# One-layer S5, pooling and FFN decoder step: the second norm and its weights on ScalarE, window sums by recurrence, and other orders in the opening and the loop

### Which function is being tuned?

```python
def _rmsnorm(x, g):
    y = xf * lax.rsqrt(jnp.mean(xf * xf, axis=-1, keepdims=True) + EPS)
    return y * g

# S5 mixer: u -> complex diagonal states per group of 16 channels
    h = lax.associative_scan(...)                  # h_t = a_bar h_(t-1) + b_bar u_t
    y = jnp.real(einsum('ghp,nlgp->nlgh', c, h)) + d_skip * u
    y = gelu(y); y = y * sigmoid(y @ w_glu)

# pooling mixer: trailing windows w = 2, 4, 8, 16, one per 128 channels
    means.append((end[..., sl] - start) / cnt)     # cumulative-sum means
    pooled = concatenate(means) - v
    out = einsum('nlgc,gcd->nlgd', pooled, w_pool) * pool_scale

# layer
    proj = _rmsnorm(x, norm_mix_g) @ w_in          # u = proj[:512], v = proj[512:]
    x = x + concatenate([y_s5, y_pool]) @ w_out
    h = _rmsnorm(x, norm_ffn_g)
    hup = h @ w_up                                 # 1024 x 5632
    conv = conv_b + sum(conv_w[k] * seq[:, k:k + l] for k in range(3))
    x = x + (gelu(conv[..., :DFF]) * conv[..., DFF:]) @ w_down
    y = _rmsnorm(x, norm_final_g)
```

### What does the change do?

- The second norm's gain is multiplied into w_up's rows. The weights now arrive in float32 through SyncE's queue (after three groups through GpSimd's) and ScalarE scales and casts them (scale_wup: eight 128x256 passes for each of the 22 groups). What is left of the norm, a scaling by the reciprocal root, goes from VectorE to ScalarE (normed2).
- The skip diagonal H8 is built by 32 ScalarE passes (skip_diag), and the absolute value tabsv is taken there too.
- The window sums (pool_sums) become one add and three scans, each carried on from the last block through wsum; the three-level adds go, and T2 with them.
- Opening: the correction to KB stands before the last combination to C8; u_out(1) and u_in(1) stand before the loads of x for the first norm (from 12) and of x2; w_out's load waits for u8; within_chunks(0) stands behind the transposes of block 2 and pool_map(0).
- Loop: gated(b-1) stands before the scans for b of at least 2; xadd 0 and 1 stand before pool_sums; in the last block the transposes of b-2 stand before the gate projection.

```diff
@@ -312,13 +315,15 @@
     for b in range(1, NBLK):
         if b < last:
             turns_in(b + 1, range(4))
+        if b == last:
+            turns_tr2(b - 2)
         turns_four("gl", b - 1, s_mix)
         if b < last:
             turns_in(b + 1, range(4, 8))
         if b == 1:
             turn(("tr1", "s"), s_te1, SAMP1 + 1)
             turn(("i", "s"), s_sie, 2)
-        if b >= 2:
+        if 2 <= b < last:
             turns_tr2(b - 2)
         if b + 2 <= last:
...
@@ -439,15 +444,14 @@
         e.wait_ge(s_kdo, 16)
         for j in range(T8):
             e.dma_start(out=T8s[:, j, :, :].rearrange("p g h -> p (g h)"), in_=kd_d[16 * (7 - j):16 * (7 - j) + 128, :]).then_inc(s_t8, 16)
+        u_out(1)
+        u_in(1)
         for n in range(12, 16):
             x1_load(n)
-        u_out(1)
         e.wait_ge(s_pw, 1)
         e.wait_ge(s_rd, 1)
         for t in range(4):
             x2_load(0, t)
-        u_in(1)
-        e.dma_start(out=g2B[:], in_=g2b_d).then_inc(s_g2b, 16)
         e.wait_ge(s_xn1, 12)
         e.dma_start(out=pst[:], in_=pstl_d).then_inc(s_pst, 16)
...
@@ -491,6 +495,18 @@
         for t in range(4):
             x2_store(last, t)
 
+        for f in range(3, NF):
+            for h in range(2):
+                if f == 3:
+                    e.wait_ge(s_op, 4 * NBLK)
+                    if h == 1:
+                        e.wait_ge(s_xn2, 4 * NBLK)
+                        for t in range(4):
+                            e.wait_ge(s_x2st[t], 16 * NBLK)
+                else:
+                    e.wait_ge(s_wsc, 2 * (f - 1) + h + 1)
+                e.dma_start(out=wsd[h][:], in_=w_up_d[f, :, 4 * h:4 * h + 4, :]).then_inc(s_wsd[h], 16)
+
         e.wait_ge(s_up, 4 * NF)
         e.dma_start(out=cst[:], in_=cstl_d).then_inc(s_cst, 16)
...
@@ -675,10 +691,10 @@
             norm1_tr(1, t)
         chunk_states(0)
         in_proj(1, range(8))
-        within_chunks(0)
         for t in range(4):
             norm1_tr(2, t)
         pool_map(0)
+        within_chunks(0)
         from_states(0)
 
...
@@ -686,11 +702,13 @@
             chunk_states(b)
             if b < last:
                 in_proj(b + 1, range(4))
+            if b == last:
+                norm2_tr(b - 2)
             gate_proj(b - 1)
             within_chunks(b)
             if b < last:
                 in_proj(b + 1, range(4, 8))
-            if b >= 2:
+            if 2 <= b < last:
                 norm2_tr(b - 2)
             if b == 1:
 
...
@@ -761,7 +779,7 @@
         def up(n):
             f, u = UNITS[n]
             if u == 0:
-                e.wait_ge(s_wup[f % 3], 16 * (f // 3 + 1))
+                e.wait_ge(s_wsc, 2 * f + 2)
             for gv in range(2):
                 h = 2 * n + gv
                 if before(h) is not None:
...
@@ -894,6 +912,35 @@
                 e.wait_ge(s_xn1, 17)
             e.activation(out=xn2[t][:], in_=x2[t][:], func=AF.Square, scale=1.0 / 32.0, accum_out=stat[:, c:c + 1]).then_inc(s_sq2)
 
+        def normed2(b, t):
+            e.wait_ge(s_rs2, 4 * b + t + 1)
+            e.wait_ge(s_sq2, 4 * b + t + 1)
+            c = 17 + 4 * b + t
+            e.activation(out=xn2[t][:], in_=x2[t][:], func=AF.Copy, scale=rstd[:, c:c + 1]).then_inc(s_xn2)
+
+
+        def scale_wup(f, h):
+            n = 2 * f + h
+            if f < 3:
+                i = (0, 1, 0, 1, 2, 2)[n]
+                src = wsm[i]
+                e.wait_ge(s_wsm[i], 16 * (1, 1, 2, 2, 1, 2)[n])
+                if n == 0:
+                    e.wait_ge(s_xn1, 17)
+                if n == 2:
+                    e.wait_ge(s_y1, NBLK)
+                if n == 4:
+                    e.wait_ge(s_xns, 1)
+                    e.wait_ge(s_xs2st, 16)
+            else:
+                src = wsd[h]
+                e.wait_ge(s_wsd[h], 16 * (f - 2))
+                if h == 0:
+                    e.wait_ge(s_up, 2 * unit[(f - 3, 1)] + 2)
+            for k in range(4):
+                ins = e.activation(out=w_up[f % 3][:, 4 * h + k, :], in_=src[:, k, :], func=AF.Copy, scale=V(V_G2 + 4 * h + k))
+            ins.then_inc(s_wsc)
+
         def evac_tr2(b, t):
             e.wait_ge(s_tr2, t2(b, t) + 1)
...
@@ -903,6 +950,14 @@
             if t == 3 and b in (1, 2):
                 e.activation(out=h2[b + 1][:, :, 0:2], in_=src[:, :, 126:128], func=AF.Copy)
             e.activation(out=h2[b][:, :, c0:c0 + 128], in_=src, func=AF.Copy).then_inc(s_te2)
+
+
+        def skip_diag(xs):
+            e.wait_ge(s_idb, 16)
+            for x in xs:
+                for k in range(4):
+                    ins = e.activation(out=H8[:, x, k, :], in_=identb[:], func=AF.Copy, scale=V(V_D8 + 4 * x + k))
+            ins.then_inc(s_h8)
 
         def cast_w_in(k):
...
@@ -930,8 +985,10 @@
             evac_tr1(0, t)
         for k in range(4, 8):
             cast_w_in(k)
-        e.wait_ge(s_ang, 2)
+        e.wait_ge(s_ptab, 6)
+        e.activation(out=tabsv[:], in_=tred[:], func=AF.Abs).then_inc(s_tav)
         e.activation(out=tabs[:], in_=tred[:], func=AF.Sin).then_inc(s_sin)
+        e.wait_ge(s_tav, 1)
         e.activation(out=tabc[:], in_=tabsv[:], func=AF.Sin, scale=-1.0, bias=V(V_HP)).then_inc(s_sin)
 
...
@@ -961,13 +1018,16 @@
             square1(n)
         normed1(8)
         normed1(9)
-        evac_in(1, range(8))
+        evac_in(1, range(4))
+        skip_diag(range(4))
+        evac_in(1, range(4, 8))
         evac_tr1(2, 0)
         normed1(10)
         evac_tr1(2, 1)
         normed1(11)
         evac_tr1(2, 2)
         evac_tr1(2, 3)
+        skip_diag(range(4, 8))
         evac_pool(0)
         square1(SAMP1)
...
@@ -980,6 +1040,11 @@
                 square1(n3 + 1)
             if b < last:
                 evac_in(b + 1, range(4))
+            if b >= 2:
+                normed2(b - 2, 3)
+            if b == last:
+                for t in range(4):
+                    evac_tr2(b - 2, t)
             tanh_gate(b - 1)
             if b + 2 <= last:
                 square1(n3 + 2)
...
@@ -1005,12 +1070,18 @@
                 normed1(n3 + 3)
                 evac_tr1(3, 2)
                 evac_tr1(3, 3)
+            if b == 3:
+                scale_wup(0, 0)
+                scale_wup(0, 1)
             square2(b - 1, 0)
             square2(b - 1, 1)
             gelu_y(b)
             square2(b - 1, 2)
+            normed2(b - 1, 0)
             evac_pool(b)
+            normed2(b - 1, 1)
             square2(b - 1, 3)
+            normed2(b - 1, 2)
             if b == 2:
                 e.wait_ge(s_sys, 1)
                 e.activation(out=ygS[:], in_=yS[:], func=AF.Gelu).then_inc(s_syg)
...
@@ -1018,9 +1089,16 @@
                 src = rb(("gl", "s"))[:, 0:4 * NS]
                 e.activation(out=src, in_=src, func=AF.Tanh, scale=0.5).then_inc(s_sth)
             if b == 3:
+                scale_wup(1, 0)
+                scale_wup(1, 1)
                 e.wait_ge(s_xas, 1)
                 e.wait_ge(s_tr1, 17)
                 e.activation(out=xn1[0][0:NS, :], in_=xs2[0:NS, :], func=AF.Square, scale=1.0 / 32.0, accum_out=stat[0:NS, 33:34]).then_inc(s_sqs)
+
+                normed2(b - 1, 3)
+                e.wait_ge(s_rsS, 1)
+                e.wait_ge(s_sqs, 1)
+                e.activation(out=xn1[0][0:NS, :], in_=xs2[0:NS, :], func=AF.Copy, scale=rstd[0:NS, 33:34]).then_inc(s_xns)
 
 
         def tap2(n):
...
@@ -1048,18 +1126,27 @@
         e.wait_ge(s_tr2, SAMP2 + 1)
         e.activation(out=h2[3][:, :, BT + 2:BT + 2 + NS], in_=rb(("tr2", "s")).bitcast(BF16).rearrange("p (k n) -> p k n", k=8)[:, :, 0:NS], func=AF.Copy).then_inc(s_te2)
         tanh_gate(last)
+        scale_wup(2, 0)
         gate(0)
         tap2(1)
         gate(1)
+        scale_wup(2, 1)
         for t in range(4):
             square2(last, t)
         tap2(2)
+        for t in range(4):
+            normed2(last, t)
         for t in range(4):
             evac_tr2(last, t)
         gate(2)
         for n in range(3, 2 * NF):
             tap2(n)
             gate(n)
+
+            for h in (1, 0):
+                f, u = UNITS[n - h]
+                if u == 1 and f + 3 < NF:
+                    scale_wup(f + 3, h)
         e.wait_ge(s_cx, 1)
         e.activation(out=cvX[:, 0:NF, :], in_=cvX[:, 0:NF, :], func=AF.Gelu).then_inc(s_gx)
         for j, t in enumerate(DT):
...
@@ -1107,10 +1194,6 @@
         TT(out=ang9[:], in0=ex, in1=smv(LI).unsqueeze(1).broadcast_to([128, NE, NQ]), op=ALU.mult).then_inc(o.up(s_v))
         reduce_angle(ang9[:], red9[:], abs9[:])
         TS(out=ps2, in0=V(V_PS, 4), scalar1=2.0, scalar2=None, op0=ALU.mult).then_inc(o.up(s_ps2))
-
-        e.wait_ge(s_idb, 16)
-        TT(out=H8[:].rearrange("p x k m -> p (x k) m"), in0=identb[:].unsqueeze(1).broadcast_to([128, 32, 128]),
-           in1=V(V_D8, 32).unsqueeze(2).broadcast_to([128, 32, 128]), op=ALU.mult).then_inc(o.up(s_h8))
 
         e.wait_ge(s_sin, 2)
```

(124 more changed lines are left out.)

4 lines of the change are left out of this document (removed).

### What does the profiler show before the change?

One profiled execution on the slowest core, in us unless ns is written; L12 is line 12 of the kernel. 1 busy time (PEld: TensorE's weight loads), 2 busy tenths in 40 slices (PEclk: granted clock), 3 DMA queues, 4 the chain that ended last, 5 costly groups with the idle time before them and its releaser, 6 DMA issues.

```text
span 761.4 us, 11944 instructions; the slowest of 8 cores (757.8 to 761.4 us)
## 1 busy us (share of the span) xinstructions
PE 663.8 (87%) x4397; PEld 324.3 (43%) x4464; DVE 498.4 (65%) x461; ACT 321.7 (42%) x420; POOL 205.6 (27%) x202
## 2 busy tenths in 40 slices
PE   0667549977778897999999999999999999999995
PEld 0334325444343444444444444444444444444442
DVE  4999969789796645776776776777777632222222
ACT  5896546443434534445445444444444111111111
POOL 3843200210202032454354343343333110000000
PEclk9987769999879999999999999999999999999999
DMA  8945981492564620364434433113110543333210
GB/s 252 330 107 159 163 258 30 134 220 94 152 159 140 170 83 28 60 107 84 84 56 83 84 56 56 29 29 55 29 28 1 201 146 110 111 110 114 87 73 31
DMA packets 35225, 81.97 MB, mean 108 GB/s; under 512 B 4960, under 2 KB 15056, under 8 KB 35136
## 3 DMA queue, kind: packets, MB, share of 16 engines
q1 hardware_dynamic: 26592, 61.11, 24.8%
q0 software_dynamic: 8576, 20.09, 15.8%
HBM read 79.12 MB, written 22.96 MB: 134 GB/s over the span
## 4 chain that ended last, share of the span: by engine, by line
PE 74%; DVE 12%; issue 5%; DMA 5%; ACT 2%; POOL 1%; SPq 1%; DVEq 0%; ACTq 0%; POOLq 0%
PE ps L775 40%; PE ps L814 21%; PE ps L631 6%; PE ps L560 3%; DMA um<-sb_uJ 2%; DMA sb_x1b<-x 1%; DMA sb_u<-um 1%; PE ps L619 1%; DVE sb_x L1212 1%; DVE sb_hM L1244 1%; DVE sb_pt L1147 1%; PE ps L542 1%; DVE sb_tB L1271 1%; DVE sb_Gp L1155 1%; DVE sb_pt L1187 1%
## 5 line engine op out<-in xcount | busy, mean ns | idle before, releaser
L775 PE MATMUL ps<-sb_h,sb_w_up 128*128 128x512 bf16 x1372 | 312.6, 379 | 6.0 <-DVE sb_cvt L1236 3.8
L1035 ACT ACTIVATE sb_cvt<-ps,sb_vecs 128x1024 f32<-128x1024 f32 (+1 forms) x88 | 106.0, 1204 | 167.1 <-PE ps L777 90.5
L1234 DVE SCALAR_TENSOR_TENSOR sb_cvt<-ps,sb_vecs,sb_cvt 128x1023 f32<-128x1023 f32 (+1 forms) x88 | 112.8, 1282 | 84.2 <-ACT sb_cvt L1035 84.2
L775 PEld LDWEIGHTS ps<-sb_h,sb_w_up 128*128 128x128 bf16 x1408 | 112.7, 97 | 129.3 <-issue 5.0
L1509 POOL TENSOR_TENSOR sb_actT<-sb_cvt 128x1024 bf16<-128x1024 f32 (+1 forms) x44 | 103.5, 2353 | 205.9 <-DVE sb_cvt L1236 186.1
L814 PE MATMUL ps<-sb_w_dn,sb_actT 128*128 128x512 bf16 x689 | 151.2, 379 | 0.9 <-issue 0.2
L1236 DVE SCALAR_TENSOR_TENSOR sb_cvt<-ps,sb_vecs,sb_cvt 128x1022 f32<-128x1022 f32 x88 | 112.8, 1282 | 9.2
L814 PEld LDWEIGHTS ps<-sb_w_dn,sb_actT 128*128 128x128 bf16 x704 | 68.7, 98 | 83.2 <-issue 0.4
L1417 POOL TENSOR_SCALAR sb_stae<-sb_stat 128x1 f32<-128x1 f32 (+2 forms) x43 | 16.5, 383 | 314.0 <-ACT sb_yo L1070 143.0
L1070 ACT ACTIVATE sb_yo<-sb_xd 128x1024 f32<-128x1024 f32 (+1 forms) x17 | 18.0, 1057 | 129.9 <-DVE sb_xd L1403 129.9
L1403 DVE TENSOR_TENSOR sb_xd<-sb_xd,ps 128x1024 f32<-128x1024 f32 (+1 forms) x17 | 20.7, 1220 | 64.5 <-PE ps L814 64.5
(11 more groups left out here) (218 smaller groups left out, 605.5 us busy)
## 6 DMA issues: line engine op xcount, KB each, us to landing
...
```

The costliest lines, as they stand in the source:

```text
L775: ins = e.matmul(o[:, i * 512:(i + 1) * 512], lhsT=w, rhs=h2[2 * u + i][:, k, 0:512], start=(k == 0), stop=(k == 7))
L1035: e.activation(out=cvt[:, n % 2, gv, 0:1024 - c0], in_=bank(2 * pair(h), 2)[:, c0:1024], func=AF.Identity, scale=cw(ch, 2), bias=cb(ch)).t ...
L1234: STT(out=c1, in0=p1, scalar=cw(ch, 1), in1=c1, op0=ALU.mult, op1=ALU.add).then_inc(o.up(s_v))
```

### How fast was the old version?

| what | value |
|---|---|
| time, median of 3 | 762.6 us (762.15 to 762.78) |
| profiled execution: its time, the slowest core's span | 762.51 us, 761.4 us |
| the cores' spans | 757.8 to 761.4 us |
| busy: TensorE, VectorE, ScalarE, GpSimd | 663.8, 498.4, 321.7, 205.6 us |
| chain that ended last: TensorE, VectorE, issue, DMA, ScalarE | 74, 12, 5, 5, 2 % |
| up-projection matmuls (L775): idle before, of it ended by VectorE's taps | 6.0 us, 3.8 us |
| DMA's busy share, 80 to 100 us | 1.03 |
| ScalarE, one 128x1024 square (L831), one 128x512 evacuation (L860, L862) | 1.05 us, 0.60 us |
| skip diagonal H8 on VectorE (L1112) | 4.42 us |

### What was predicted before the run?

TensorE was taken to bound the time from about 310 us on, so gains must come earlier: loop -9, up-projection start -3.5, opening -5 and -1.5, sum -19, less 2 for y: -17, 745.6 us, 8 times in 10 within 734 to 756.

### What happened to the run time?

New time over old: 1.0342, so slower.

The changed kernel takes 788.57 us (median of 4, 787.56 to 790.86) beside 762.69 us before: a ratio of 1.0342, 95% interval 1.032 to 1.0363. It is 26 us slower, where 17 us faster was forecast. The profiled execution took 790.86 us, its slowest core's span is 789.8 us; the cores' spans run from 783.7 to 789.8 us.

The account below looks back on a forecast made before the run.

Parts of the forecast that it names:

- The opening's term: Opening: putting the bulk loads behind u's round trip gains 5 of the chain's 26 us for u.
- this term for the y round trip: Opening: 2 us taken off the summed gain because the y round trip now meets the moved loads.
- the strongest way to slower: Deferred loads crowd the y round trip, ScalarE in order holds evacuations in every block: 768 us; slower given 0.05.
- The other part of the opening: Opening: KB's correction and the angle's absolute value leave VectorE's path, some 3 us, half hidden: -1.5.
- The loop's -9 us: Loop, three blocks: of up to 19 us of work leaving VectorE, 9 counted as path.
- The single prices: Loop, per block: four normalizations 5.1 us; window sums' adds 6.1, replaced by scans, add and copy at 4.1, saving 2.
- The start of the up-projection: Up-projection's start: four more normalizations (5.1 us) leave VectorE ahead of the taps, where 6.0 us idle: -3.5.
- the weights' scaling in the up-projection: Up-projection: eight ScalarE passes of 0.37 us, 3 us per group of about 14 us; no effect expected either way.

### Why was the prediction wrong?

**The main cause of the 26 us: the opening's bulk loads were moved into the path of the y round trip.** The change put the reading of u for block 1 ahead of the loads of x, x2 and w_out (8 MB read), and u's reading waits for within_chunks(0), TensorE's products on block 0's u, which came later than before. The loads started from 95 us on instead of from 67 to 80 us. The DMA engines were empty from 80 to 95 us (share 0.01, before 1.04) and full from 100 to 125 us, just when block 0's y goes to DRAM and back (the y round trip, which the gate projection waits for). Its eight writes took 22.6 us to issue instead of 7.8, and the first gate projection started 19.1 us later (133.4 against 114.3, medians over the cores). With the loads alone put back the changed kernel took 763.9 us, 1.0003 of before; the same move made alone in the old kernel cost 12 us (775.2). The late within_chunks, which needs the diagonal from 32 ScalarE passes, adds the rest: with both put back and the loads left in their new place the kernel took 773.9 us instead of 788.6. It adds this only where the loads stand behind it in the queue, since with the loads alone put back no cost of it shows.

**The opening's term was wrong in sign.** The prediction took 5 us as gained out of the chain's 26 us for u, and took off 2 us for the y round trip "which now meets the moved loads". The mechanism was seen, its size was not: against the 2 us stand 23.1 us at the first gate (133.4 with the loads moved, 110.3 with them put back alone), and 19.1 for the opening as a whole, where 4.5 had been counted as gained. The step that failed is this term for the y round trip, and behind it reading the chain's long wait for u (17.16 and 9.21 us) as a price that goes away with a new order. The bytes stay, and the engines need some 25 us for them in any order; what the order sets is who waits. Before, u waited, at a time when VectorE and ScalarE still had block 0 to do and y did not exist yet. After, y waited, and with it nearly all work: from 120 to 134.4 us TensorE and VectorE did nothing and ScalarE 2.07 us of work. The prediction named this as the strongest way to slower, at 768 us, and gave slower 1 in 20.

**The other part of the opening was right.** VectorE lost tabsv's product and gave KB earlier; block 0's chunk inputs start 2.6 us earlier (61.2 against 63.8 us), 1.5 had been counted. The diagonal's 4.42 us on VectorE never were in the chain: VectorE waited for the sines behind it.

**The loop's -9 us came to about -4 at most, and in the changed kernel to -1.** The prediction took 9 of the 19 us of work that leave VectorE in three blocks as path. The single prices were right: three scans of 512 elements took 3.45 to 3.63 us (1.15 had been estimated for one), the sums of a block 4.3 to 4.5 us instead of 6.1, and four norms of 1.28 us left VectorE. With the loads put back, the stretch from the first gate to block 3's chunk inputs took 87.8 us instead of 91.6. But these 3.8 us hang on the new order of the gating products (VectorE's products of y with its gate, moved ahead of the scans) and not on the work that left: with the loads back and the gating products behind the scans again, the stretch took 91.6 to 92.6 us on the six cores read (90.6 to 94.4 before the change), and VectorE waited 4.63 us in one piece there for TensorE's output projection, at most 2.5 before the change. So the share taken as path is the step that failed here. Block 3 gave half of the 3.8 us back: from its chunk inputs to the up-projection it took 41.1 to 42.1 us on seven cores and 44.8 on the eighth, against 40.4 before (1.9 us by the medians of the two starts). VectorE no longer ends most waits: in the changed kernel it stands 3% in the chain, TensorE 80%, so that more work taken from it frees little. What lengthens block 3 is the same order, the gating products ahead of the scans: with them behind the scans block 3 took 40.0 to 40.2 us on the six cores. The time did not fall by it (763.7 to 766.4 us), since block 2's input projection then waited for those products and its 3.8 us were lost.

**The start of the up-projection had the wrong sign as well.** The four last norms leave VectorE, where they stood ahead of the taps, and 3.5 us were counted as gained. In the change they stand on ScalarE behind its taps of the third unit, which wait for TensorE to end that unit; only then come four norms of 1.14 us (4.25 us), transposes one by one and four evacuations. From the first up-projection to the down-projection the kernel takes 350.0 us instead of 343.8. With the norms ahead of those taps it took 346.6, so 3.4 of the 6.2 us are this order. Even then nothing is gained: TensorE waited 4.17 us there for ScalarE's copies of the transposes, where it had waited 3.80 for VectorE's taps. Of the other 2.8 us, 1.1 are a longer wait within the transposes that follow the first unit (1.71 us instead of 0.57 in the trace of the changed kernel, ended by ScalarE's copies). Another 1.1 lie behind the start of the fourth unit, where the granted clock of the first 50 us was 0.94 instead of 0.97 (core 3). The rest was not traced.

**Right: the weights' scaling in the up-projection costs nothing that shows there.** One 128x256 pass took 0.50 us, not the 0.37 estimated, so 4 us a group; but ScalarE is busy only 172.83 of the 250 us from 310 to 560, and in the whole changed kernel the up-projection's matmuls waited 2.6 us, all of it at the start:

```profile
310.00:560.00 250.00, 243.62 (x1380) 113.95 (x1379) 168.68 (x132) 172.83 (x263) 87.95 (x57) 0.98 0.38 100
```

(the changed kernel; its first 14 us still belong to the late start). From the fourth unit to the down-projection the cores took 294.3 us before and 295.4 with the loads put back (medians), and from 340 us on TensorE was busy without a gap on core 3 and at full clock in both.

The balance of the changed kernel with the loads put back, against the old one, by medians over the cores: -4.0 us at the first gate, -3.8 to block 3, +1.9 in block 3, +6.2 to the down-projection, -0.2 behind it, together +0.1. The work taken from VectorE was real, but it was hardly on the path, and part of it was given back in the fixed order of the engine that got it.

### What carries over to other kernels?

A long DMA wait in the chain is often the bill for bytes that someone has to wait for. Before moving loads out of its way, write down which small round trip passes next, and whether the loads' new place in the queue stands behind a wait: here an idle stretch of 15 us in front and a full one of 25 us behind cost more than the wait that was removed. And when work moves from a busy engine to a free one, look at the instruction that it stands behind there: ScalarE was free, but in order, and the norms' slot behind a wait for TensorE cost 3.4 us where a gain of 3.5 had been counted. The share of a busy engine's work that is on the path has to be read from who waits for it: here the engine that lost the work waited for TensorE instead.

### What did the runs show that had not been expected?

- A DMA's issue itself becomes long when the engines are behind: one 64 KB write took up to 6.13 us in SyncE's queue, where the median is 0.59. With w_out's load, half of the bytes and on GpSimd's queue, issued 26 us earlier, the eight took 8.67 us instead of 22.63. A full share of the engines does not tell it: the eight took 7.76 us before the change at a share of 1.00, at the end of the loads. The Trainium skill, DMA: Bandwidth & Descriptors, section Queues, rings and completion order, has each DMA engine take turns between its queues packet by packet. The run agrees in so far as GpSimd's load delayed SyncE's writes; it doesn't show the packets.
- ScalarE's small passes cost more than their size suggests: 0.39 us for 128x128 and 0.50 us for 128x256 with a scale for each partition, against 0.60 us for an evacuation of 128x512.
- A wait costs twice on TensorE. The clock granted in its idle stretch from 120 to 134.4 us was 0.50 (1.2 of 2.4 GHz), and the gate projection behind it took 5.80 us instead of 3.62.
